# First weights in own staging buffers; values and ones of branch B in one product, its diagonal masked by bias products

## What was changed

The first stage gets a stage of its own for its weights: five staging buffers of their own, one for `ki` and four for `qi`, loaded without waiting for a free buffer. GpSimd no longer waits for the sine tables before them, only before it makes its own tables. The table work is woven later among the rows of x, and some positions in the queues of the query projection move.

In branch B the values are stored as groups of 192 columns: head 0, ones, head 1. One product of 128 columns then gives a head's output in one half of the partitions and its sums in the other half; two products take the place of four. The normalisation reads the halves crossed: two Ln of 64 partitions instead of one of 128, and two multiplications of 64 partitions instead of one. Ln and Exp share a buffer. In diagonal tiles the multiplication by the mask on VectorE is gone; TensorE adds a product of `cbig` (-30000 for later keys) with the identity to the scores, 128 columns for each head. The ones are set once, by GpSimd at the end of the latent stage. Several small tensors of branch B move into tensors that are idle then (`yT[1]`, `wb[1]`).

```diff
@@ -198,7 +198,6 @@
 
             def pool_const():
                 pool.wait_ge(const_ld[1].s, 16)
-                pool.wait_ge(trig_ready.s, 2)
                 yield 0.01
...
@@ -266,6 +265,32 @@
 
             return {"sp": sp_load(), "pool": pool_load()}, lambda: None
 
+        first_ld = [sig("first_ld%d" % k) for k in range(5)]
+        first_done = [sig("first_done0"), sig("first_done1")]
+
+        def first_weights_stage(st):
+
+            parts = [("ki", 0, 72)] + [("qi", s0, 128) for s0 in range(0, 512, 128)]
+            buf = ring(st, "first", [128, 8, 128], F32, 5)
+
+            def sp_first():
+                for m, (name, s0, n) in enumerate(parts):
+                    src, c0 = W[name][:2]
+                    sp.dma_start(out=buf[m][:, :, 0:n], in_=src[0:1024, c0 + s0:c0 + s0 + n].rearrange("(kc p) n -> p kc n", p=128)).then_inc(first_ld[m].s, 16)
+                    yield (m + 1) / 5
+
+            def pool_first():
+                for m, (name, s0, n) in enumerate(parts):
+                    pool.wait_ge(first_ld[m].s, 16)
+                    k = W[name][4]
+                    pool.tensor_tensor(out=wb[k][:, 0:8, s0:s0 + n], in0=buf[m][:, :, 0:n], in1=GK_NORM.unsqueeze(2).to_broadcast([128, 8, n]), op=ALU.mult).then_inc(first_done[k].s, 1)
+                    if m in (0, 4):
+                        pool.wait_ge(first_done[k].s, 1 if m == 0 else 4)
+                        pool.sem_inc(w_ready[k].s, 1)
+                    yield (m + 1) / 5
+
+            return {"sp": sp_first(), "pool": pool_first()}, lambda: None
...
@@ -377,7 +402,8 @@
         def pool_tables(Ct, St, f0, half, gain):
             cosv = COS[:, :, f0:f0 + half]
             sinv = SIN[:, :, f0:f0 + half]
-            C4 = Ct[:].rearrange("p i (a d) -> p i a d", a=2)
+            pool.wait_ge(trig_ready.s, 2)
+            C4 = Ct.rearrange("p i (a d) -> p i a d", a=2)
...
@@ -514,7 +540,7 @@
                             i = 2 * t + a
                             inst = pe_mm(X[:, a, :], lambda kc: hT[:, kc, i * 128:(i + 1) * 128], lambda kc: w[:, kc, 0:512], 8)
                         inst.then_inc(iq_x.s, 1)
-                    yield (t + 0.4) / (N + 1)
+                    yield (t + 0.3) / (N + 1)
...
-                            yield (t + 0.7 + 0.3 * half) / (N + 1)
+                            yield (t + 0.75 + 0.25 * half) / (N + 1)
...
-                        yield (t + 0.4 + 0.3 * half) / (N + 1)
+                        yield (t + 0.3 + 0.45 * half) / (N + 1)
...
@@ -768,10 +794,9 @@
         LAG = 3
         NP = 6
 
-        def attention_stage(st, steps, pe_score_pass, pe_value_pass, span_of, scale, mask_of, yTn):
+        def attention_stage(st, steps, pe_score_pass, pe_value_pass, span_of, scale, mask_of, yTn, crossed=False):
 
             pT = ring(st, "pT", [128, 2, 512], BF16, NP)
-            lnd = ring(st, "lnd", [128, 512], F32, 2)
             rec = ring(st, "rec", [128, 512], F32, 2)
...
@@ -820,12 +845,17 @@
                     m = n - LAG - 1
                     if m >= 0 and m == last[block_of[m]]:
                         k = block_of[m]
+                        po = pairs[2 + k % 2]
                         act.wait_ge(at_pv.s, b_pv + m + 1)
-                        n1 = ac_inc(act.activation(out=lnd[k % 2][:], in_=pairs[2 + k % 2][:, 1, :], func=AF.Ln))
                         if k >= 2:
                             act.wait_ge(at_o.s, b_o + k - 1)
+                        if crossed:
+                            act.activation(out=rec[k % 2][0:64, :], in_=po[64:128, 0, :], func=AF.Ln)
+                            n1 = ac_inc(act.activation(out=rec[k % 2][64:128, :], in_=po[0:64, 1, :], func=AF.Ln))
+                        else:
+                            n1 = ac_inc(act.activation(out=rec[k % 2][:], in_=po[:, 1, :], func=AF.Ln))
                         act.wait_ge(ac.s, n1)
-                        act.activation(out=rec[k % 2][:], in_=lnd[k % 2][:], func=AF.Exp, scale=-1.0).then_inc(at_r.s, 1)
+                        act.activation(out=rec[k % 2][:], in_=rec[k % 2][:], func=AF.Exp, scale=-1.0).then_inc(at_r.s, 1)
...
@@ -842,7 +872,12 @@
                         dve.wait_ge(at_r.s, b_r + k + 1)
                         if k >= 2:
                             dve.wait_ge(at_y.s, b_y + k - 1)
-                        dve.tensor_tensor(out=et[k % 2][:], in0=pairs[2 + k % 2][:, 0, :], in1=rec[k % 2][:], op=ALU.mult).then_inc(at_o.s, 1)
+                        po = pairs[2 + k % 2]
+                        if crossed:
+                            dve.tensor_tensor(out=et[k % 2][0:64, :], in0=po[0:64, 0, :], in1=rec[k % 2][0:64, :], op=ALU.mult)
+                            dve.tensor_tensor(out=et[k % 2][64:128, :], in0=po[64:128, 1, :], in1=rec[k % 2][64:128, :], op=ALU.mult).then_inc(at_o.s, 1)
+                        else:
+                            dve.tensor_tensor(out=et[k % 2][:], in0=po[:, 0, :], in1=rec[k % 2][:], op=ALU.mult).then_inc(at_o.s, 1)
                         yv = yTn[:, b, c * 512:(c + 1) * 512]
...
@@ -866,20 +901,30 @@
             c, b, j = step
             return max(j - 4 * c, 0) * 128, 512
 
-        def pair_scores(qT_of, kT_of):
+        def pair_scores(qT_of, kT_of, diagonal=False):
+
             def score_pass(step, ps):
                 c, b, j = step
                 lo, hi = causal_span(step)
+                bias = diagonal and j >= 4 * c
                 for h in range(2):
                     inst = pe.matmul(ps[:, h, lo:hi], lhsT=kT_of(2 * b + h)[:, j * 128:(j + 1) * 128], rhs=qT_of(2 * b + h)[:, c * 512 + lo:c * 512 + hi],
-                                     start=True, stop=True, skip_group_check=True)
+                                     start=True, stop=not bias, skip_group_check=True)
+                if bias:
+                    for h in range(2):
+                        inst = pe.matmul(ps[:, h, lo:lo + 128], lhsT=cbig[:, :], rhs=identb[:, :], start=False, stop=True, skip_group_check=True)
                 return inst
             return score_pass
 
-        def mask_diagonal(step):
-            c, b, j = step
-            lo, hi = causal_span(step)
-            return (tri01[:, :], lo, lo + 128) if j >= 4 * c else None
+        def crossed_values(vals):
+
+            def value_pass(step, po, p_, start, stop):
+                c, b, j = step
+                lo, hi = causal_span(step)
+                for h in range(2):
+                    inst = pe.matmul(po[:, h, lo:hi], lhsT=vals[:, j, b, 64 * h:64 * h + 128], rhs=p_[:, h, lo:hi], start=start, stop=stop, skip_group_check=True)
+                return inst
+            return value_pass
...
-                run(part(const_stage(), -1.0, 0.02), part(rows_stage(pk), 0.0, 0.85), part(tables_stage([(CI, SI, 0, 8, None)]), 0.03, 0.04),
-                    part(load_stage(["ki", "qi"]), 0.05, 0.3), part(index_keys_stage(pk, CI, SI, kiT, wall[:], wabs, wsgn, eyes, sgn_x, sgn_y), 0.23, 0.98),
+                run(part(const_stage(), -0.3, 0.13), part(rows_stage(pk), 0.0, 0.85), part(tables_stage([(CI, SI, 0, 8, None)]), 0.14, 0.15),
+                    part(first_weights_stage(pk), 0.05, 0.25), part(index_keys_stage(pk, CI, SI, kiT, wall[:], wabs, wsgn, eyes, sgn_x, sgn_y), 0.23, 0.98),
                     part(index_queries_stage(pk, CI, SI, wabs, qiT), 0.25, 1.0))
...
-            rf = None if keys else ring(st, "bhrf", [128, 8, 32], F32, 2)
-            m1 = None if keys else ring(st, "bhm1", [128, 8, 32], F32, 2)
-            m2 = None if keys else ring(st, "bhm2", [128, 8, 32], F32, 2)
+
+            spare = [wb[1][:, k, :].bitcast(F32).rearrange("p (h d) -> p h d", h=8) for k in range(6)]
+            rf, m1, m2 = spare[0:2], spare[2:4], spare[4:6]
...
-                            act.activation(out=vals[:, t, :, :], in_=X[:, 1, :].rearrange("p (h d) -> p h d", h=8), func=AF.Copy).then_inc(bh_v.s, 1)
+                            act.activation(out=vals[:, t, :, :].rearrange("p b (e d) -> p b e d", e=3)[:, :, 0:3:2, :], in_=X[:, 1, :].rearrange("p (b e d) -> p b e d", b=4, e=2), func=AF.Copy).then_inc(bh_v.s, 1)
...
-            vbu = sbt(pb, "vbu", [128, NT, 8, 64], BF16)
+
+            vbu = sbt(pb, "vbu", [128, NT, 4, 192], BF16)
...
+                krope, krsq, kr_b, CB, SB = [yT[1][:, k // 2, (k % 2) * 1024:(k % 2 + 1) * 1024].bitcast(F32).rearrange("p (i d) -> p i d", d=32) for k in range(5)]
...
+                ones_set = sig("ones_set")
+
+                def ones_stage():
+                    def pool_ones():
+                        pool.memset(vbu[:, :, :, 64:128], 1.0).then_inc(ones_set.s, 1)
+                        yield 1.0
+                    return {"pool": pool_ones()}, lambda: None
...
+                    run(part(latent_stage(ps_, cqT, ckvT, krope)), part(tables_stage([(CB, SB, 8, 16, G_KNB)]), 0.0, 0.1), part(up_stage(), 0.1, 1.0), part(ones_stage(), 2.0, 3.0))
...
```

(26 more changed lines are left out.)

## What the kernel has to compute

```python
h = rms_norm(x, g_norm[layer])
proj = h @ w_in[layer]
(q_a, k_a, v_a, q_i, k_i, w_i, z_a, c_q, c_kv, k_rope, z_b, q_m, z_m,
 gate_logits) = jnp.split(proj, split_at, axis=-1)
...
q_i = partial_rope(q_i.reshape(b, s, IDX_HEADS, IDX_DIM), cos_a[:, :, None], sin_a[:, :, None])
k_i = partial_rope(k_i, cos_a, sin_a)
...
# branch B: 8 heads, S = 2048, 96 wide queries and keys, 64 wide values
sc = jnp.einsum('bqhd,bkhd->bhqk', qb, k).astype(jnp.float32) * scale
sc = jnp.where((key_pos[None, :] <= q_pos[:, None])[None, None], sc, NEG)
p = jax.nn.softmax(sc, axis=-1).astype(v.dtype)
return jnp.einsum('bhqk,bkhd->bqhd', p, v)
...
# each branch is multiplied by silu(z), projected, gated and merged; out = x + merged @ w_out
```

## The kernel as it stood

| what | value |
|---|---|
| median of 3 runs | 1486.47 us (1485.99 to 1488.6) |
| profiled execution, its own time | 1486.39 us |
| its span on the slowest core | 1485.1 us (cores: 1467.5 to 1485.1) |
| PE busy | 1167.0 us (79%) |
| ACT busy | 941.6 us (63%) |
| DVE busy | 835.8 us (56%) |
| POOL busy | 383.5 us (26%) |
| branch B's attention, start of its first score product | 862.14 us |
| its last multiplication into yT | 1047.68 us |
| 900 to 960 us: PE, ACT busy of 60 us; granted clock | 54.49, 54.51; 1.00 |
| 870 to 900 us: PE, ACT busy of 30 us; granted clock | 28.49, 19.70; 0.53 |
| DMA in windows of 10 us from 10, 20 and 30 us | 185, 234 and 272 GB/s |

### Profiler output for the unedited kernel

The page is one execution under the profiler, slowest core; times in us unless marked ns, Lnnn a source line. Parts: engine busy times, 40 slices in busy tenths (PEclk is TensorE's granted clock), DMA queues, the critical chain, the costliest instruction groups (busy, mean ns, idle before and its releaser), DMA issues.

```text
span 1485.1 us, 23790 instructions; the slowest of 8 cores (1467.5 to 1485.1 us)
## 1 busy us (share of the span) xinstructions
PE 1167.0 (79%) x6760; PEld 489.1 (33%) x6829; DVE 835.8 (56%) x1375; ACT 941.6 (63%) x1442; POOL 383.5 (26%) x786
## 2 busy tenths in 40 slices
PE   1768886546289778889567779999885899999996
PEld 1442332112145222226334322222342344444432
DVE  4558889999766567765763352211234445555433
ACT  3437887999646689985467868999577332232300
POOL 2322233556536400003344450000004023223100
PEclk9888997766669799999788959999999999999999
DMA  7302101000210100003330040000004123333267
GB/s 216 111 2 58 44 16 30 1 1 22 54 40 10 38 1 1 1 1 61 85 86 1 1 114 1 1 0 1 1 1 128 29 64 79 85 92 93 79 192 240
DMA packets 118446, 77.38 MB, mean 52 GB/s; under 512 B 16560, under 2 KB 107824, under 8 KB 118320
## 3 DMA queue, kind: packets, MB, share of 16 engines
q1 hardware_dynamic: 113712, 67.47, 17.5%
q10 hardware_dynamic: 4608, 8.39, 1.5%
HBM read 67.42 MB, written 8.39 MB: 51 GB/s over the span
## 4 chain that ended last, share of the span: by engine, by line
PE 55%; ACT 13%; issue 13%; DVE 10%; DMA 4%; POOL 3%; ACTq 0%; DVEq 0%; POOLq 0%; SPq 0%
PE bank L279 33%; PE bank L874 7%; ACT sb_pT L819 5%; PE bank L889 5%; DMA sb_xres<-x 3%; PE bank L891 3%; DVE sb_scr L1094 2%; PE bank L1057 2%; PE bank L1043 2%; ACT sb_scr L1141 1%; DVE sb_bhss L1471 1%; DMA sb_stg<-w_in 1%; POOL sb_wb L260 1%; ACT sb_lnd L824 1%; PE bank L633 1%
## 5 line engine op out<-in xcount | busy, mean ns | idle before, releaser
L819 ACT ACTIVATE sb_pT<-bank 128x1024 bf16<-128x1024 f32 (+1 forms) x336 | 286.6, 904 | 43.5 <-PE bank L874 33.5
L279 PE MATMUL bank<-sb_wb,sb_hT 128*128 128x512 bf16 (+2 forms) x1003 | 212.3, 371 | 46.7 <-ACT sb_qiT L751 21.3
L279 PE MATMUL bank<-sb_hT,sb_wg 128*128 128x512 bf16 x753 | 181.8, 382 | 4.2 <-DVEq L76 3.4
L1197 DVE TENSOR_SCALAR_CACHE_REDUCE sb_scr<-sb_irow,sb_bmid 128x384 bf16<-128x384 f32 (+2 forms) x144 | 155.0, 1142 | 6.2 <-POOL sb_bmid L1148 4.5
L1752 ACT ACTIVATE sb_sg<-bank 128x512 f32<-128x512 f32 x96 | 57.2, 596 | 155.2 <-PE bank L279 149.8
L279 PE MATMUL bank<-sb_hT,sb_wb 128*128 128x512 bf16 x373 | 108.3, 451 | 53.9 <-ACT sb_yT L749 39.3
L260 POOL TENSOR_TENSOR sb_wg<-sb_stg,sb_gk 128x1024 bf16<-128x1024 f32 x24 | 48.3, 2027 | 386.0 <-DMA sb_stg<-w_in 248.1
L279 PEld LDWEIGHTS bank<-sb_wb,sb_hT 128*128 128x128 bf16 x1024 | 98.5, 107 | 147.5 <-issue 82.0
L1141 ACT ACTIVATE sb_scr<-sb_irow,sb_bmid 128x2048 bf16<-128x2048 f32 (+4 forms) x80 | 142.2, 1799 | 2.7 <-POOL sb_bmid L1148 2.6
L836 DVE TENSOR_TENSOR sb_pT<-sb_pT,sb_maskT 128x1024 bf16<-128x1024 bf16 (+3 forms) x160 | 97.3, 628 | 41.9 <-ACT sb_pT L819 41.2
L891 PE MATMUL bank<-sb_pT,sb_ones 128*64 128x512 bf16 (+3 forms) x640 | 119.9, 370 | 0.0
(11 more groups left out here) (233 smaller groups left out, 1866.2 us busy)
## 6 DMA issues: line engine op xcount, KB each, us to landing
sb_stg<-w_in SPq DMA_DIRECT2D x61, 512.0 KB, 4.7
sb_xin<-x SPq DMA_DIRECT2D x16, 512.0 KB, 7.0
sb_xres<-x SPq DMA_DIRECT2D x32, 256.0 KB, 5.2
out<-sb_oo ACTq DMA_DIRECT2D x32, 256.0 KB, 5.2
sb_stg<-w_br SPq DMA_DIRECT2D x24, 256.0 KB, 3.0
sb_stg<-w_mem SPq DMA_DIRECT2D x8, 512.0 KB, 4.5
sb_stg<-w_out SPq DMA_DIRECT2D x8, 512.0 KB, 4.9
sb_stg<-w_uq SPq DMA_DIRECT2D x18, 64.0 KB, 2.4
```

The source lines that it names most:

```text
L279: inst = pe.matmul(ps_ap, lhsT=lhs_of(kc), rhs=rhs_of(kc), start=(kc == 0), stop=(kc == kch - 1))
L819: act.activation(out=pT[n % NP][:, :, lo:hi], in_=pairs[n % 2][:, :, lo:hi], func=AF.Exp, scale=float(scale)).then_inc(at_p.s, 1)
L1197: dve.tensor_scalar(out=jv[i % 2][:, 0:(i + 1) * 128], in0=row(i), scalar1=mid[:, c:c + 1], scalar2=0.0, op0=ALU.is_ge, op1=ALU.add, accum ...
```

## On the chip

About level: a run takes 0.48% less time than it did.

The changed kernel took 1483.62 us (median of 21 runs) against 1488.60 us before in the same runs; the ratio is 0.9952, 95% interval 0.9935 to 0.9969, that is about 7 us less. In some executions the cores of one die, or of both, run in a slower state with a lower clock (one of these 21 before, four after); the medians include them and the ratio leaves them out.

| what | before | after |
|---|---|---|
| its span on the slowest core | 1485.1 us | 1484.6 us (cores: 1466.9 to 1484.6) |
| PE, ACT, DVE, POOL busy | 1167.0, 941.6, 835.8, 383.5 us | 1148.0, 949.6, 822.3, 386.0 us |
| first query product (mean of 8 cores) | 36.0 us | 31.2 us |
| from there to the end of the first stage | 74.6 us | 71.5 us |
| branch B's attention, to the next stage's first product | 185.4 us | 185.6 us |

What follows compares the result with a forecast made beforehand. The start was taken as held up by two staging buffers and the table wait, later tiles as bound by computing, branch B by ScalarE's exponential. Sum: 1486.5 - 7 + 1 - 1 = 1479.5 us, range 1469 to 1489.

Steps and rivals of the forecast that it cites:

- Two staging buffers held up the queue that also brings x: Start of the kernel: the queue bringing x issues the next weight chunk only at 17.77 us; two staging buffers hold up both.
- The size, 7 us: First stage: queries start near 29 us instead of 36.02 us, and the 7 us carry to the end of the stage.
- The wait for the sine tables as part of what had to be removed: Start: GpSimd touches a weight at about 16 us, behind a 14.76 us wait; without it and with five buffers, issue ends by about 10 us.
- 1 us for the earlier rows: First stage: earlier rows of x take a further 1 us off the kernel's time.
- Branch B about nothing (plus 1 us forecast): Branch B's attention: 2 us won in the four longest blocks, against second logarithms, bias products and a longer tail; net plus 1 us.
- the 1.02 us of one exponential that the forecast used: Branch B's attention: ScalarE's exponential, 1.02 us a step, becomes the limit where TensorE needed 1.09 us.
- the other side only (slower by 15 us): Branch B: less busy TensorE keeps the clock low longer, bias products and logarithms paid in full, 15 us or more: 1494 us; slower 0.12.
- Bias products in place of VectorE's mask: Branch B: bias products count among the costs within the branch's net plus 1 us, with no size of their own.
- the mask off the path except in the first blocks: Branch B: the mask removed from VectorE was off the path except in the first blocks; no size given.

## Afterwards

### Why the prediction was right

The forecast was 1479.5 us, 7 us less, all of it from the first stage. Measured was 0.9952 (0.9935 to 0.9969) of 1486.5 us, 1479.3 us. The main cause is as said: with five buffers the weights and the rows of x no longer hold each other up, and the first stage ends 7.9 us earlier (102.7 against 110.6 us). With this part alone the kernel took 0.9926 (0.9900 to 0.9953) of its time, with branch B's part alone 1.0003 (0.9972 to 1.0033). That the sum came out within 1 us is luck: the first stage was forecast as 7 us for the earlier start and 1 us for the rest, and it was 4.8 and 3.1 us, the second by a cause that the forecast did not have.

**Two staging buffers held up the queue that also brings x: right.** Five buffers alone, with the wait for the sine tables left in, brought the first query product from 36.0 to 31.4 us, the end of the stage from 110.6 to 105.7 us, and the kernel to 0.9943 (0.9918 to 0.9968). The gain shows as a hole that is filled. Core 5 (PE, PEld, DVE, ACT, POOL busy, granted clock, mean busy share of the DMA engines, GB/s), before:

```profile
15.00:20.00 5.00, 0.00 (x0) 0.00 (x0) 0.78 (x1) 4.82 (x10) 4.14 (x5) 1.00 0.43 126
```

and after:

```profile
15.00:20.00 5.00, 1.84 (x16) 1.33 (x14) 1.22 (x2) 4.58 (x8) 2.23 (x2) 1.00 0.99 306
...
25.00:30.00 5.00, 0.36 (x4) 0.09 (x1) 1.61 (x8) 1.75 (x5) 1.45 (x2) 1.00 0.96 275
```

Over the eight cores the share between 15 and 20 us was 0.32 before and is 0.99 after, and the last chunk landed at 33.5 us before and lands at 28.7 us after.

**The size, 7 us: too large, it was 4.8 us.** The forecast had everything issued by about 10 us, some 5.4 MB in by about 27 us, and the products from 29 us. The 2 us from landing to product held; the term that was mis-sized is the arrival. The last chunk went out at 18.18 us on core 5 and was multiplied at 29.20 us, as soon as it had landed, so the products began at 31.2 us (mean of the cores). SyncE does not issue at a fixed pace: one row of x took it 5.39 us. The timeline of before (core 4) showed it already, in the fourth row's issue:

```profile
5.71 4.40 SPq L318 DMA_DIRECT2D sb_xin<-x  x1
```

The forecast took no account of it: the queue issues nothing more for 4.40 us. But the late issue is not shown to be what cost the 2 us. From 15 us on the DMA engines had next to no idle time left that an earlier issue could have used: their share was 0.99, 0.95 and 0.98 in the three windows of 5 us from there (means of the cores). And when the last chunk landed on core 5, rows of x issued behind it had already had their part of the transfers: 969 packets of 4096 bytes had gone, where the six rows ahead of it make 768, so about 0.8 MB. No run sent the chunk ahead of more rows.

**The wait for the sine tables as part of what had to be removed: not needed.** With five buffers and the wait left in place GpSimd multiplied the last chunk at 29.07 us, without the wait at 29.20 us. With five buffers it holds up nothing. With two it held a full buffer: before, GpSimd multiplied the first chunk at 16.54 us (core 4), behind the tables, and the next chunk was issued at 17.77 us. What the wait alone was worth there no run shows.

**1 us for the earlier rows: wrong in cause and size.** The rest of the first stage became 3.1 us shorter (74.6 to 71.5 us), and at most 0.3 us of it comes from tables and rows: with five buffers alone it took 74.3 us, with five buffers and only the moved places of the query projection 71.8 us. Those three lines of fractions in the diff were not priced at all. The list of waits before had the place (core 4; waited for, us in total, times, longest us):

```profile
PE bank L528 <- ACT sb_qiT L540: 13.2, 8, 3.1
```

TensorE waited 13.2 us in this stage for ScalarE's copy out of the one bank for transposes; with the moved places it was 5.7 us, and 3.6 us more were waited for the rows. With other waits that grew, all its idle time in the stretch fell by only 1.4 us (20.7 to 19.3 us from before to after, means of the cores); the other 1.7 us are busy time (53.9 to 52.2 us), with a mean granted clock of 0.875 before and 0.908 after. Whether the clock rose because of the change or differs by execution is not shown.

**Branch B about nothing (plus 1 us forecast): right, plus 0.2 us, and made up as said, with one exception.** Switching between half-width and full-width products had cost TensorE about 0.1 us each time: 0.53 us from the scores to the values and 0.56 us back, against 0.43 us from the scores to the full-width values after the change. Before (core 4), the weights of the values were loaded at the moment of their product (985.00 us, as the product itself), after it 0.21 us ahead (994.57 and 994.78 us):

```profile
985.00 0.11 PEld L889 LDWEIGHTS bank<-sb_pT,sb_vbu 128*64 128x64 bf16 x2 [0.42 <-issue]
```

The Trainium skill, "TensorE: Matmul & The Clock Gate", section "Step-by-step: what each phase is for", says that the next tile's weights load while the current matmul runs; the trace agrees for the full-width products and shows none of it at the switch to the half-width pair. With the switches gone TensorE needs less than ScalarE, whose pace of 0.955 us becomes the step's (TensorE now waits for the exponentials, and products added to a step lengthened it by only 0.04 us), and the blocks come out as follows (us from one end of a block to the next, clock undisturbed; the pace is below the 1.02 us of one exponential that the forecast used, since successive ones overlap):

| steps in block | before | after | reason |
|---|---|---|---|
| 8 | 8.6 | 9.0 | second Ln, bias products |
| 12 | 12.8 | 12.95 | the same, less 0.13 us in a full step |
| 16 | 17.2 | 16.8 | twelve full steps outweigh it |

In sum the last twelve blocks would be about 0.5 us longer, near the forecast; the measured plus 0.2 us also needs effects of the clock that happen to cancel: time at 1.2 GHz saved at the start, and later dips that cost 3.3 us on core 5.

The exception is the clock, which the forecast had on the other side only (slower by 15 us). Before, the granted clock was 0.50, the level of 1.2 GHz, for the first 36 us of the attention (until 900.1 us on core 5) and 1.00 (2.4 GHz) afterwards. Windows of 10 us on core 5 (PE, PEld, DVE, ACT, POOL busy, granted clock, DMA share, GB/s), before:

```profile
872.00:882.00 10.00, 10.00 (x48) 2.48 (x48) 6.05 (x13) 7.62 (x12) 4.77 (x4) 0.50 0.71 184
882.00:892.00 10.00, 8.56 (x38) 1.92 (x37) 5.67 (x7) 5.93 (x9) 6.65 (x4) 0.50 0.52 133
892.00:902.00 10.00, 10.00 (x42) 1.99 (x41) 2.46 (x6) 6.44 (x10) 0.85 (x1) 0.59 0.00 0
```

and after:

```profile
872.00:882.00 10.00, 7.86 (x44) 3.67 (x44) 5.82 (x7) 9.38 (x15) 6.07 (x4) 0.83 0.69 180
882.00:892.00 10.00, 7.69 (x46) 3.49 (x44) 3.40 (x4) 9.24 (x13) 2.67 (x2) 1.00 0.09 28
892.00:902.00 10.00, 7.69 (x49) 3.67 (x47) 2.07 (x3) 9.22 (x13) 0.00 (x0) 1.00 0.01 2
```

The first four blocks became 1.9 us shorter (31.3 to 29.4 us, means of the cores). How long the clock stays low there also differs by execution: with the first stage's part alone, where branch B is as before, it rose after some 20 us on two of the cores. Later the changed kernel has two short dips that the one before has not (core 5):

```profile
950.00:955.00 5.00, 4.98 (x27) 2.37 (x26) 0.00 (x0) 3.44 (x5) 0.00 (x0) 0.77 0.01 2
...
975.00:980.00 5.00, 4.21 (x12) 1.59 (x13) 1.98 (x3) 3.66 (x5) 0.00 (x0) 0.66 0.00 0
```

Each lengthens a block by 1.5 to 1.8 us on this core (14.5 against 13.0, 18.6 against 16.8 us). So the third four blocks take 53.3 us instead of 51.0, and the last four 65.5 us as before, their 1.5 us of gain spent on the other dip. One core had a dip in the second four blocks as well and took 188.3 us where the others took 185.2 us.

The dips belong to the new attention: all 16 traces of cores with it (the whole change, branch B's part alone) have at least two, none of the 32 with the old one has any after the fifth block. And each of their 38 dips after the fourth block begins in, or within 1.1 us after, an idle gap of TensorE at the end of a block, in which it waits for ScalarE, which has two Ln and an Exp to make there. The gap was at most 0.82 us before and is 1.8 to 2.1 us after (core 5, the first product behind it), before:

```profile
984.09 0.59 PE L874 MATMUL bank<-sb_qbT,sb_kbT 96*128 96x512 bf16 x2 [0.71 <-ACT sb_pT L819]
```

and after:

```profile
994.35 0.59 PE L911 MATMUL bank<-sb_qbT,sb_kbT 96*128 96x512 bf16 x2 [2.11 <-ACT sb_pT L844]
```

This shows only that they come together, and most such gaps have no dip behind them. Redundant columns in the full steps made the attention 190.1 us long, with one dip gone and another come earlier, but they left these gaps (1.8 to 1.9 us), so they do not test it. What sets the dips is open, and so is why the clock stayed low at the start before.

**Bias products in place of VectorE's mask: priced as a cost, and worth more than they cost.** With the mask put back on VectorE the attention took 193.9 us instead of 185.6 us: the masks queue behind a longer block end, TensorE waits for them, and more dips of the clock come. The forecast had called the mask off the path except in the first blocks; that held for the block end before, not for the new one. In the second four blocks, which make 5.5 of the 8 us, 2.8 us are in undisturbed blocks as well (9.7 against 9.0 us each) and the rest goes with dips of the clock; for the first four it was not separated.

### What to carry to other kernels

Where one queue issues both a stream and staged weights, a ring that is too small blocks the stream as well; price the cure by the stretch in which the DMA engines stand idle and by when the last needed transfer lands, and not by the wait at the head of the consumer's queue. Moved positions in an in-order queue are a change of their own: look up the wait that ends at that instruction in the list of waits before calling them neutral, and add up all idle time of the engine afterwards, since other waits take the place of the one that went. When an engine is relieved and the next one is 10% away, only that 10% is won, and what an operation elsewhere was hidden by must be looked at again.

### What was not expected of the hardware

- Granted clock of 0.50 while TensorE was busy 10.00 of 10 us (872 to 882 us, before, core 5), under 184 GB/s of DMA on that core; and 0.59 in the next 10 us but one, with TensorE busy 10.00 us and no DMA. At half the clock the same products fill twice the time, so part of that busy time is the low clock itself. The Trainium skill, "TensorE: Matmul & The Clock Gate", section "What's actually happening", says that activity releases the throttle. Here 28 us of a nearly always busy TensorE (872 to 900 us), two of three of its products half-width ones, passed at 0.50 before the clock rose.
- Issuing one load of 512 KB took SyncE 0.43 us at first. On core 5 of the changed kernel, with four loads in flight the issue of a chunk took 0.60 to 0.76 us; with five in flight (the small constants not counted) that of a row of x took 5.39, 2.21 and 3.16 us and ended 0.2 to 0.6 us after an earlier load had landed (at 10.64, 14.10 and 17.81 us). So the long issues look like waits for the transfers ahead.
- A half-width product of TensorE after a full-width one, and the reverse, cost about 0.1 us more here than full-width products in a row (0.53 and 0.56 us against 0.43 us).
